# The head of a feed-forward stage with three plain slab pairs, another VectorE order, and unrolled blocks on TensorE

## The edit

Six slabs (three gate and up pairs) of each stage are taken plain in place of four: 8 jobs on the activations before the norm, then 4 on the normed ones, then groups 6 and 7 of block 0. The VectorE list of the head is reordered: the weights of job 3 come first, then the scaling of jobs 0 and 1, and the making of the normed tiles after that, in two parts with a `prepare` between them. The tiles of the second pair go to another buffer (`gate_c`). At a block's end the product P3 of the last group comes behind the first down tile and P4, where it came behind six tiles. The `Fori` over blocks 1 to 3 becomes a Python loop on TensorE; the other engines keep their loops. Counters of semaphores follow (not shown).

```diff
--- before.py
+++ after.py
...
+PLAIN = 6
...
-                    for i in range(0 if b else GROUPS, 2 * GROUPS)]
+                    for i in range(0 if b else 2 * PLAIN, 2 * GROUPS)]
...
-                for g in range(4 + RAW):
+                for g in range(PLAIN + RAW):
                     load_slab(s0 + g, gate_up(0, g))
-                for g in range(4 + RAW, GROUPS):
+                for g in range(PLAIN + RAW, GROUPS):
...
-                def first_pair():
-                    gates(name, 0, ACT.Silu, True)
+                def gate(i, c):
+                    wait_use_freed(act, u0 + i)
+                    nc.scalar.activation(c, c, ACT.Silu).then_inc(gate_out, 1)
+                def plain_pairs():
+                    prepare(J0 + 3)
+                    gate(0, up_c[:, 0])
+                    gate(1, up_c[:, 1])
+                    prepare(J0 + 4)
+                    prepare(J0 + 5)
                     act.wait_ge(normed, KT * (STAGE[name] + 1))
                     b_high(nb[:, P1, 0], B11)
                     b_high(b12[:, 0], B12)
                     b_high(nb[:, P2, 0], B21)
                     b_high(nb[:, P3, 0], B22)
                     for e in range(2):
-                        prepare(J0 + e + 4)
-                        wait_use_freed(act, u0 + 2 + e)
-                        act.wait_ge(job_done, J0 + 4)
-                        high(e, sil[:, e])
-                def second_pair():
-                    for k, (dst, src) in enumerate(((P5, B11), (P7, B12), (P6, B22))):
+                        prepare(J0 + 6 + e)
+                        gate(4 + e, gate_c[:, e])
+                    prepare(J0 + 8)
+                    prepare(J0 + 9)
+                    for tile, (i, c) in enumerate(((2, up_c), (3, up_c), (6, gate_c), (7, gate_c))):
+                        wait_use_freed(act, u0 + i)
+                        act.wait_ge(job_done, J0 + 8)
+                        high(tile, c[:, tile % 2])
+                    for k, (dst, src) in enumerate(((P5, B11), (P7, B12), (P6, B22), (P4, B21))):
                         act.wait_ge(turned_b, 4 * STAGE[name] + k + 1)
                         b_high(nb[:, dst, 0], src)
                     for e in range(2):
-                        prepare(J0 + 6 + e)
-                        act.wait_ge(job_done, J0 + 4 + e + 1)
+                        prepare(J0 + 10 + e)
+                        act.wait_ge(job_done, J0 + 8 + e + 1)
                         act.wait_ge(mid_ready, MID0[name] + e + 1)
-                        free(nc.scalar.activation(halves(sil[:, e]), slot(u0 + 4 + e)[:, :, 0:HALF], ACT.Silu), u0 + 4 + e)
-                        if e == 0:
-                            act.wait_ge(turned_b, 4 * STAGE[name] + 4)
-                            b_high(nb[:, P4, 0], B21)
+                        free(nc.scalar.activation(halves(up_c[:, e]), slot(u0 + 8 + e)[:, :, 0:HALF], ACT.Silu), u0 + 8 + e)
...
-                def third_tile():
-                    wait_use_freed(act, u0 + 6)
-                    high(2, sil[:, 0])
-                def fourth_tile():
-                    wait_use_freed(act, u0 + 7)
-                    high(3, sil[:, 1])
-                first_pair()
-                second_pair()
-                start_groups(4, 0, J0 + 7, J0 + 8, third_tile, fourth_tile)
-                groups(4, 0)
+                def fifth_tile():
+                    wait_use_freed(act, u0 + 10)
+                    high(4, up_c[:, 0])
+                def sixth_tile():
+                    wait_use_freed(act, u0 + 11)
+                    high(5, up_c[:, 1])
+                plain_pairs()
+                start_groups(PLAIN, 0, J0 + 11, J0 + 12, fifth_tile, sixth_tile)
+                groups(PLAIN, 0)
...
-                def first_pair():
+                    free(V.tensor_tensor(halves(c), slot(u0 + i)[:, :, 0:HALF], halves(c), ALU.mult), u0 + i)
+                def norm(tiles):
+                    for t in tiles:
+                        V.scalar_tensor_tensor(out=f[:, t], in0=h[:, t], scalar=gain[g_pre][t], in1=R[:, :],
+                                               op0=ALU.mult, op1=ALU.mult).then_inc(normed, 1)
+                def scale(k, c):
+                    dve.wait_ge(gate_out, GATE0[name] + k + 1)
+                    V.tensor_tensor(c, c, R[:, :], ALU.mult).then_inc(gate_scaled, 1)
+                def multiply_scaled(i, k, c):
+                    dve.wait_ge(gate_scaled, GATE0[name] + k + 1)
+                    multiply(i, c)
+                def plain_pairs():
+                    base = 4 * STAGE[name]
+                    prepare(J0 + 3)
+                    for e in range(2):
+                        take_scaled(up_c[:, e], J0 + e, u0 + e)
+                    for e in range(2):
+                        scale(e, up_c[:, e])
                     if name == "ffn1":
                         for aux_name in ("gains", "convw", "spatial"):
                             wait_freed(dve, aux_name)
-                    for t in range(KT):
-                        V.scalar_tensor_tensor(out=f[:, t], in0=h[:, t], scalar=gain[g_pre][t], in1=R[:, :],
-                                               op0=ALU.mult, op1=ALU.mult).then_inc(normed, 1)
-                    take_scaled(sil[:, 0], J0, u0)
-                    take_scaled(sil[:, 1], J0 + 1, u0 + 1)
-                    prepare(J0 + 3)
-                    for e in range(2):
-                        scale_gate(name, e)
+                    norm(range(0, 4))
+                    prepare(J0 + 4)
+                    norm(range(4, KT))
+                    multiply_scaled(2, 0, up_c[:, 0])
+                    multiply_scaled(3, 1, up_c[:, 1])
+                    prepare(J0 + 5)
                     dve.wait_ge(normed, KT * (STAGE[name] + 1))
                     b_low(0, nb[:, P1], B11)
                     b_low(1, b12, B12)
+                    take_scaled(gate_c[:, 0], J0 + 4, u0 + 4)
+                    prepare(J0 + 6)
+                    scale(2, gate_c[:, 0])
                     b_low(2, nb[:, P2], B21)
                     b_low(3, nb[:, P3], B22)
-                    for e in range(2):
-                        dve.wait_ge(gate_scaled, GATE0[name] + e + 1)
-                        multiply(2 + e, e)
-                        prepare(J0 + 4 + e)
-                    for e in range(2):
-                        wait_use_freed(dve, u0 + 2 + e)
-                        low(e, sil[:, e])
-                def second_pair():
-                    base = 4 * STAGE[name]
+                    take_scaled(gate_c[:, 1], J0 + 5, u0 + 5)
+                    prepare(J0 + 7)
+                    scale(3, gate_c[:, 1])
+                    multiply_scaled(6, 2, gate_c[:, 0])
+                    prepare(J0 + 8)
+                    multiply_scaled(7, 3, gate_c[:, 1])
+                    prepare(J0 + 9)
                     dve.wait_ge(b_lo, 8 * STAGE[name] + 4)
                     V.tensor_tensor(B11, B11, B12, ALU.subtract).then_inc(turned_b, 1)
+                    for tile in range(2):
+                        wait_use_freed(dve, u0 + 2 + tile)
+                        low(tile, up_c[:, tile])
                     dve.wait_ge(turned_b, base + 1)
                     V.tensor_tensor(B12, B22, B12, ALU.subtract).then_inc(turned_b, 1)
+                    for tile in range(2):
+                        wait_use_freed(dve, u0 + 6 + tile)
+                        low(2 + tile, gate_c[:, tile])
                     dve.wait_ge(turned_b, base + 2)
                     V.scalar_tensor_tensor(out=B22, in0=B11, scalar=-1.0, in1=B22, op0=ALU.mult, op1=ALU.subtract)\
                         .then_inc(turned_b, 1)
+                    b_low(4, nb[:, P5], B11)
                     dve.wait_ge(turned_b, base + 3)
                     V.scalar_tensor_tensor(out=B21, in0=B22, scalar=-1.0, in1=B21, op0=ALU.mult, op1=ALU.subtract)\
                         .then_inc(turned_b, 1)
-                    b_low(4, nb[:, P5], B11)
-                    prepare(J0 + 6)
                     b_low(5, nb[:, P7], B12)
-                    prepare(J0 + 7)
                     b_low(6, nb[:, P6], B22)
                     dve.wait_ge(turned_b, base + 4)
                     b_low(7, nb[:, P4], B21)
+                    prepare(J0 + 10)
+                    prepare(J0 + 11)
...
-                def third_tile():
-                    wait_use_freed(dve, u0 + 4)
-                    multiply(6, 0)
-                def fourth_tile():
-                    wait_use_freed(dve, u0 + 6)
-                    low(2, sil[:, 0])
-                    wait_use_freed(dve, u0 + 5)
-                    multiply(7, 1)
-                    wait_use_freed(dve, u0 + 7)
-                    low(3, sil[:, 1])
-                first_pair()
-                second_pair()
-                start_groups(4, 0, third_tile, fourth_tile)
-                groups(4, 0)
+                def fifth_tile():
+                    wait_use_freed(dve, u0 + 8)
```

(39 more changed lines are left out.)

## The program it belongs to

```python
def macaron_ffn(x, g_pre, w_gate, w_up, w_down, g_post):
    n = rms_norm(x, g_pre)
    f = (jax.nn.silu(n @ w_gate) * (n @ w_up)) @ w_down      # 1024 -> 4096 -> 1024
    return x + 0.5 * rms_norm(f, g_post)
```

## Baseline

| | before |
|---|---|
| time, median of 3 runs | 1728.52 us (1726.25 to 1731.19) |
| profiled execution: its own time, its span | 1730.09 us, 1728.2 us |
| TensorE matmul busy | 1611.1 us, 93%, 11,586 matmuls |
| VectorE busy | 1064.3 us, 62% |
| ScalarE busy | 668.2 us, 39% |
| GpSimd busy | 203.7 us, 12% |
| mean granted TensorE clock | 0.972 of full |
| chain of work that ended last, TensorE's share | 80% |

### Its profile

How to read it: one execution, slowest core, us unless ns; L and a number is a source line. 1 busy time by engine, 2 the same in 40 slices (tenths; PEclk the granted TensorE clock), 3 DMA queues, 4 the chain that set the end, 5 groups by cost and what they waited for, 6 DMA issues and landing times.

```text
span 1728.2 us, 28039 instructions
## 1 busy us (share of the span) xinstructions
PE 1611.1 (93%) x11586; PEld 1556.8 (90%) x11586; DVE 1064.3 (62%) x1426; ACT 668.2 (39%) x1066; POOL 203.7 (12%) x179
## 2 busy tenths in 40 slices
PE   7899999999999979997989989789999999999996
PEld 6899999999999979996879749689999999999995
DVE  4873575476477478998555432686457547646745
ACT  5452353254155343221543333444235325424531
POOL 2020120121021000004010010002012002102200
PEclk9999999999999989998999999899999999999998
DMA  4222232232233222323242541122233223322321
GB/s 143 74 76 96 74 98 98 75 98 98 75 98 98 98 81 74 98 77 104 98 148 101 183 159 49 49 63 84 78 94 98 95 63 95 116 74 74 98 74 55
DMA packets 137901, 159.12 MB, mean 92 GB/s; under 512 B 3197, under 2 KB 130769, under 8 KB 137768
## 3 DMA queue, kind: packets, MB, share of 16 engines
q1 hardware_dynamic: 131648, 136.06, 24.8%
q0 software_dynamic: 6032, 21.19, 3.5%
q10 hardware_dynamic: 96, 0.02, 0.0%
HBM read 152.22 MB, written 5.40 MB: 91 GB/s over the span
## 4 chain that ended last, share of the span: by engine, by line
PE 80%; DVE 15%; ACT 2%; issue 1%; DMA 1%; POOL 0%; ACTq 0%; DVEq 0%; POOLq 0%
PE slot L1688 38%; PE slot L1797 36%; DVE f L1512 6%; DVE wp L1145 2%; DVE R L1160 2%; PE slot L1740 1%; PE slot L1732 1%; DVE f L1180 1%; ACT wp L656 1%; PE slot L2019 1%; DVE h L1184 1%; PE slot L2038 1%; DVE f L1224 1%; DMA kring<-in_cache_mem_v_dram 1%; DMA graw<-in_conv_ln_b_dram 0%
## 5 line engine op out<-in xcount | busy, mean ns | idle before, releaser
L1797 PE MATMUL slot<-nb,wu 128*128 128x288 f32 x4704 | 632.7, 295 | 10.6 <-issue 5.9
L1797 PEld LDWEIGHTS slot<-nb,wu 128*128 128x128 f32 x4704 | 628.3, 188 | 12.9 <-issue 8.2
L1688 PE MATMUL slot<-mid,wp 128*128 128x288 f32 x4224 | 583.5, 299 | 39.6 <-DVE wp L1145 20.1
L1688 PEld LDWEIGHTS slot<-mid,wp 128*128 128x128 f32 x4224 | 574.5, 192 | 45.1 <-issue 36.1
L656 ACT ACTIVATE wp<-raw 128x1024 fp32r<-128x1024 f32 x120 | 127.0, 1059 | 391.2 <-PE slot L1688 365.6
L1145 DVE TENSOR_TENSOR wp<-raw,wp 128x1024 fp32r<-128x1024 f32 x120 | 146.8, 1224 | 132.7 <-ACT wp L656 132.7
L1688 PE MATMUL slot<-n,wp 128*128 128x288 f32 x1152 | 165.6, 303 | 21.2 <-DVE n L1166 17.2
L573 POOL TENSOR_TENSOR raw<-raw,q 128x512 f32<-128x512 f32 x56 | 80.2, 1432 | 873.6 <-DVE wu L1280 561.3
L1688 PEld LDWEIGHTS slot<-n,wp 128*128 128x128 f32 x1152 | 158.8, 193 | 25.9 <-issue 19.4
L1408 DVE TENSOR_TENSOR f<-slot,f 128x576 f32<-128x576 f32 x48 | 36.3, 755 | 135.4 <-PE slot L1688 135.4
L1512 DVE SCALAR_TENSOR_TENSOR f<-glu,convw,f 128x512 f32<-128x512 f32 x240 | 111.7, 542 | 0.0
(11 more groups left out here) (236 smaller groups left out, 1408.1 us busy)
## 6 DMA issues: line engine op xcount, KB each, us to landing
raw<-in_ffn_w_gate_dram SPq DMA_DIRECT2D x32, 1024.0 KB, 5.5
raw<-in_ffn_w_up_dram SPq DMA_DIRECT2D x32, 1024.0 KB, 5.5
raw<-in_ffn_w_down_dram SPq DMA_DIRECT2D x32, 1024.0 KB, 5.0
raw<-in_mix_w_in_dram SPq DMA_DIRECT2D x8, 1024.0 KB, 5.4
kring<-in_cache_mem_k_dram POOLq DMA_DIRECT2D x6, 1024.0 KB, 5.4
kring<-in_cache_mem_v_dram POOLq DMA_DIRECT2D x6, 1024.0 KB, 5.8
raw<-in_xattn_w_k_dram SPq DMA_DIRECT2D x4, 1024.0 KB, 5.0
raw<-in_xattn_w_v_dram SPq DMA_DIRECT2D x4, 1024.0 KB, 4.9
```

The source lines that it names most:

```text
L1688: ins = pe.matmul(slot(u)[:, half, 0:HALF], wp[:, J % 2, wi, kt], X(xi, kt, half), start=kt == 0 and k == 0, stop=kt == KT - 1 and k == le ...
L1797: ins = pe.matmul(dst[:, 0:HALF], wu[:, p, wi, kt], nb[:, p, xi, kt], start=start and kt == 0 and k == 0, stop=kt == KH - 1 and k == len(P ...
```

## On the chip

Run time stayed within half a per cent, down by 0.23%.

| | before | after |
|---|---|---|
| median, 12 runs each | 1728.95 us (1724.96 to 1731.59) | 1724.93 us (1721.34 to 1726.71) |
| profiled execution: its time, its span | 1730.09 us, 1728.2 us | 1724.08 us, 1722.3 us |
| matmuls on TensorE | 11,586 | 11,634 |
| mean granted clock | 0.972 | 0.969 |

The ratio is 0.9977, with a 95% interval of 0.9968 to 0.9985: the changed kernel is faster by 4.0 us, or 0.23%.

The account below looks back on a forecast made before the run. TensorE was taken to bound both feed-forward stages, through idle time and matmul count. The terms -13.2 - 3.4 + 6.4 + 9 - 7.5 - 1.5 summed to -10.2 us, giving 1719 us, range 1709 to 1729.

Parts of the forecast that it names:

- The waits for job 3: In both stage heads, waits of 6.94 and 6.28 us vanish because VectorE splits those weights first: about 13.2 us less.
- The slow running behind the waits: Job 3 in both heads takes 8.0 to 8.1 us where 6.37 is usual; removing this saves some 3.4 us.
- The price of more plain jobs: In each stage two groups (168 matmuls) become four plain jobs (192); 48 more matmuls in all cost 6.4 us.
- The new wait for job 10: In each head VectorE has near 14 us between job 9's and 10's weights; TensorE waits about 4.5 us, 9 together.
- perhaps run slowly: Job 10 in each head might run slowly behind its new wait; no size was given.
- Unrolling: On TensorE, "issue" waits before group products, read as entries of six looped blocks, go: 6 to 9 us, 7.5 in the sum.
- The earlier P3: At block ends, VectorE is free sooner before the down jobs: 1 to 2 us less weight waiting, 1.5 in the sum.

## Looking back

### Why the prediction was wrong

In what follows the head of a feed-forward stage is the stretch of plain jobs, numbered from 0, with the groups that complete block 0 up to the first output of the down projection. The blocks are what comes between the first down output of block 0 and that of block 3. A job cannot start before VectorE has split its weights.

Forecast were 10 us less (1719 us); measured were 4.0 us less (1724.93 us), which is inside the forecast's range of 1709 to 1729 us but a far smaller gain. The forecast had a sum of parts: the two waits for job 3 and the slow job behind each go (16.6 us), 48 more matmuls cost 6.4 us, a new wait for job 10 costs 9 us, unrolling gives 7.5 us, and the earlier P3 gives 1.5 us. Against this sum of 10.2 us the feed-forward stages of the two profiled executions differ by 3.2 us. Of the 7.0 us between, some 3.7 lie in the heads, 1.9 in the unrolling and 1.5 in P3.

**The waits for job 3: right.** The waits of 6.94 and 6.28 us ahead of the fourth job are gone, since VectorE now splits its weights at once behind the reciprocal; 300 matmuls run from 37.74 us on without a gap. The slow running behind the waits went with them. It was forecast at 3.4 us, from the duration of 48 matmuls (8.0 to 8.1 us, with the last one's full length) less a distance between starts (6.37 us). Starts compared with starts, the fourth job took 8.21 us in both stages, 1.84 us more than usual: 3.7 us together, of which about 3.1 us are the lower clock and the rest a short wait for the next job's weights.

**The price of more plain jobs: right.** 24 matmuls more a stage, at 0.133 us, are 3.2 us, and the head's ledger closes with it. For the first stage: -6.94 - 1.84 + 3.2 + 3.78 + 2.7 = +0.90 us, and +0.91 measured between the reciprocal and the first down output. For the second: -6.28 - 1.84 + 3.2 + 3.78 + 2.7 = +1.56, and +1.55 measured. The terms are the old wait, the slow job behind it, the added matmuls, the new wait and the slow job behind that.

**The new wait for job 10: the step that failed.** The wait itself was foreseen, at 4.5 us a stage; it came out at 3.8, because VectorE takes 14.0 us from the start of job 9's weights to the start of job 10's (79.3 to 93.3) and 1.2 us more for the split itself, while TensorE has work for 11.6 us from the same moment. What was missed is what hangs on it. The forecast took back the slow job behind the old wait in full, 3.4 us, and for the new wait wrote only that job 10 would "perhaps run slowly", with no term in the sum. It did, and longer: 25 matmuls took 6.2 us in place of 3.5, at a granted clock of 0.50, so 2.7 us a stage and 5.4 us together. The head was forecast to be better by 1.2 us and is worse by 2.5 us. That TensorE's idle time is the cause was tested: with 26 matmuls of no use in the wait, and the wait for the weights left in place, the job ran at full clock and the heads were 5.3 us shorter. With job 10's weights split four VectorE operations earlier both wait and slow stretch went, the heads were 13.3 us shorter, and the kernel took 1712.1 us.

The page "TensorE: Matmul & The Clock Gate" of the Trainium skill, section "What's actually happening", says that the array's clock is gated by recent activity, to 1.2 GHz when idle and 2.4 GHz when busy, with nothing between. The trace agrees: only 0.50 and 1.00 last, and the filler kept it at 1.00.

**Unrolling: right in kind, too large.** It was taken as the cost of six block entries and put at 7.5 us, though the waits it was read from were four, of 5.9 us in all. Only the four jumps back cost; the first pass of each loop is entered for nothing (141.92 us from block 0 to block 1 in the loop, 141.94 unrolled). A jump costs 0.8 to 1.9 us by the pace of the blocks, 5.6 us in all. Unrolled alone, the kernel before took 1722.95 us, and its blocks were 5.8 us shorter. So this term was 1.7 to 1.9 us too large.

The page "Advanced Engine Details and Errata" of the Trainium skill, section "Control Flow Timing", puts a compare-and-branch at about 108 ns, which by an estimate from that page would make the four jumps 0.4 us. The 5.6 us measured are far above it, so here most of a jump's price is something other than the branch instruction. The traces point to the loading of instructions: with the loop each jump goes with two more instruction packets of 16 KB (100 packets against 92 unrolled), the first of which starts 1.1 to 1.5 us ahead of TensorE's wait. That TensorE waits for it is not shown by a run.

**The earlier P3: missed.** P3 is a product of a block's last group, moved ahead of five tiles of the down projection. Forecast at 1.5 us, it gave nothing. Blocks in the changed kernel take 141.9 us, as they do with P3 in its old place and the loop unrolled, and the wait of 0.96 us ahead of the second down job, which it was to shorten, was 0.97 us before.

**The main cause of the measured outcome.** The 4 us come from TensorE's unrolled blocks: they are shorter by 5.6 us, and with the loop put back the changed kernel took 1733.8 us, slower than the kernel before (1729.3 us in the runs it was compared with). The heads give about 2.5 us of that back in the profiled execution. The new order and the plain jobs free 16.9 us there, and spend 19.4: 6.4 us on more matmuls, 7.6 us on waiting for job 10's weights, and 5.4 us on running at half clock behind those waits.

### What to carry to other kernels

A wait on TensorE is to be priced with the work at half clock behind it, and this for the new waits of a change as for the old: here 3.8 us of waiting cost 6.5 us. When a change lifts work of a helper engine out of one gap, lay that engine's list against TensorE's jobs to the end of the stretch; the operation that feeds the next job comes ahead of those whose results are needed later. Here moving one weight split ahead of four operations gave 12.8 us, three times what the whole change gave. Parts that go together are worth timing apart: the unrolling alone, one line, took 1722.95 us and was at least as good as everything together (1724.93 us).

### What the runs showed of the hardware that was not expected

A shorter wait had the dearer slow stretch. After a wait of 6.94 us, 3.3 us of work ran at 1.2 GHz (54.2 to 57.4, a loss of 1.5 us); after one of 3.78 us it was 5.9 us (94.6 to 100.5, a loss of 2.7 us). In the first case the clock had fallen at 50.6, well ahead of the work, in the second at 93.7, just before it, and it rose about 6.8 us after the fall in both. In a further execution, with the same wait and only the loop put back, it rose after some 3.4 us already. So neither the length of the wait nor that of the slow stretch gives the loss by itself. With the idle time cut to 0.32 us by the filler the clock didn't fall.

A jump back over a block of about 1,056 matmuls, on the engine that bounds the kernel, cost 1.4 us in the mean of four, while falling into the loop cost nothing. Each jump went with two more instruction packets of 16 KB than the unrolled code had, one just before TensorE fell idle and one just after it resumed.
